# Order of the gathers in the second expert pass, and of the squares in the compression, of a hybrid decoder layer

## What was changed

In the second expert pass the semaphores of the dots grow from 12 to 20 (`DS`). After the first twelve pairs GpSimd also begins the dots of the next eight tokens; from then on, when a batch is released, it begins the four rows of the batch three ahead and then the four dots of the batch five ahead, where it had alternated dots and rows of the batch three ahead. In the compression ScalarE makes the squares ahead of the moves.

```diff
@@ compress_stage
         @block.scalar
         def _(act):
+            for g, (at, m) in enumerate(sets):
+                for n in range(at, at + m):
+                    last = nc.scalar.activation(squares[n], Z[:, tiles[n], :], ACT.Square)
+                last.then_inc(q_squared, 1)
             for e in range(2):
                 for kv in range(2):
                     for odd in range(2):
...
             last.then_inc(moved, 1)
-            for g, (at, m) in enumerate(sets):
-                for n in range(at, at + m):
-                    last = nc.scalar.activation(squares[n], Z[:, tiles[n], :], ACT.Square)
-                last.then_inc(q_squared, 1)
@@ experts_stage
-        d_got = k.sems(ctx, *[f"d_got{e}" for e in range(SLOTS)])
+        DS = SLOTS + 2 * BT
+        d_got = k.sems(ctx, *[f"d_got{e}" for e in range(DS)])
...
-                                             bass.IndirectOffsetOnAxis(f.place[:, s:s + 1], 0)).then_inc(d_got[s % SLOTS], 16)
+                                             bass.IndirectOffsetOnAxis(f.place[:, s:s + 1], 0)).then_inc(d_got[s % DS], 16)
...
             for s in range(SLOTS):
                 fetch_dots(s)
                 fetch_rows(s)
+            for s in range(SLOTS, DS):
+                fetch_dots(s)
             for b in range(NB - SLOTS // BT):
                 pool.wait_ge(summed, 2 * b + 2)
                 for i in range(BT):
-                    fetch_dots(b * BT + SLOTS + i)
                     fetch_rows(b * BT + SLOTS + i)
+                for i in range(BT):
+                    if b * BT + DS + i < TX:
+                        fetch_dots(b * BT + DS + i)
...
-                        act.wait_ge(d_got[s % SLOTS], 16 * (s // SLOTS + 1))
+                        act.wait_ge(d_got[s % DS], 16 * (s // DS + 1))
```

## What the kernel has to compute

```python
def peer_ffn(h, lp):
    def block(hb):
        ...
        e = i1 * N_KEYS + i2
        gate = jax.nn.softmax(cv, -1)
        act = jax.nn.gelu(jnp.einsum('td,thkd->thk', hb, lp['peer_u'][e]).astype(jnp.float32))
        return jnp.einsum('thk,thkd->td', (gate * act).astype(hb.dtype), lp['peer_v'][e])

def nsa_project(zn, pos, lp):
    ...
    qn = rmsnorm(q, lp['q_norm'])
    qr = rope(qn, pos)
    ...

def compress(kv_raw, lp):
    ...
    part = jnp.einsum('csekd,ersdf->crekf', chunks, w1)
    hid = part[0:nc, 0]
    for r in range(1, CMP_RATIO):
        hid = hid + part[r:r + nc, r]
    ...
    hid = jax.nn.gelu(hid + pe_bias[None, :, None, :])
    out = jnp.einsum('nekf,efd->nekd', hid, lp['cmp_w2'])
    kc = rmsnorm(out[:, 0], lp['k_norm'][0])
    return kc, out[:, 1], jnp.arange(nc) * CMP_STRIDE + CMP_BLOCK - 1
```

## Baseline

| | |
|---|---|
| median of 3 runs | 3174.7 us (3160.8 to 3177.0) |
| profiled execution: time, span | 3185.55 us, 3183.7 us |
| granted TensorE clock, mean of the span | 0.903 |
| busy TensorE, VectorE, ScalarE, GpSimd | 2701.7, 1464.0, 1027.6, 867.5 us |
| gathers of dots, of rows | 320 and 320; GpSimd busy 352.9 and 363.9 us |

### Its profile

One profiled execution on the slowest core, in us unless ns is written; L12 is line 12 of the kernel. 1 busy time (PEld: TensorE's weight loads), 2 busy tenths in 40 slices (PEclk: granted clock), 3 DMA queues, 4 the chain that ended last, 5 costly groups with the idle time before them and its releaser, 6 DMA issues. The chain is left out here.

```text
span 3183.7 us, 52459 instructions
## 1 busy us (share of the span) xinstructions
PE 2701.7 (85%) x20580; PEld 2263.0 (71%) x20580; DVE 1464.0 (46%) x3242; ACT 1027.6 (32%) x1843; POOL 867.5 (27%) x782
## 2 busy tenths in 40 slices
PE   5974776698975698699999878799999899999968
PEld 5973775587754697699999878566676666766648
DVE  3254442423644423339999855333443434444442
ACT  2012110122431120214444466434443444444431
POOL 0000000000000000001111444566677676776710
PEclk8987997798676799899999999899999999999989
DMA  2200000332201221125555444888999898988932
GB/s 100 83 28 6 4 8 30 109 104 74 78 1 45 67 66 67 40 87 186 187 183 185 155 166 160 317 296 288 313 319 321 308 317 278 320 320 309 317 113 71
DMA packets 206156, 511.49 MB, mean 161 GB/s; under 512 B 31986, under 2 KB 99058, under 8 KB 204338
## 3 DMA queue, kind: packets, MB, share of 16 engines
q1 hardware_dynamic: 149618, 340.46, 31.8%
q0 software_dynamic: 56320, 167.98, 15.0%
HBM read 463.91 MB, written 48.56 MB: 161 GB/s over the span
## 5 line engine op out<-in xcount | busy, mean ns | idle before, releaser
L2052 POOL TENSOR_TENSOR wide<-wide,sif 128x2048 f32<-128x2048 f32 (+1 forms) x10 | 50.9, 5086 | 1749.5 <-DVE wide L2168 1749.5
L2302 POOL DMA_INDIRECT dots<-dots,place x320 | 352.9, 1103 | 246.0 <-PE ps L2356 98.7
L2306 POOL DMA_INDIRECT v_row<-in_peer_v,expert x320 | 363.9, 1137 | 97.6 <-issue 97.6
L1917 PE MATMUL ps<-h_hi,u_hi 128*128 128x320 f32 x1024 | 321.2, 314 | 10.2 <-DVE u_lo L2074 10.2
L2328 PE MATMUL ps<-h_hi,u_hi 128*128 128x256 f32 x1024 | 302.4, 295 | 23.4 <-DVE u_lo L2432 11.4
L1917 PE MATMUL ps<-h_lo,u_hi 128*128 128x320 f32 x1024 | 317.1, 310 | 0.0
L1917 PE MATMUL ps<-h_hi,u_lo 128*128 128x320 f32 x1024 | 316.8, 309 | 0.0
L2328 PE MATMUL ps<-h_hi,u_lo 128*128 128x256 f32 x1024 | 294.4, 288 | 21.9 <-issue 21.7
L2328 PE MATMUL ps<-h_lo,u_hi 128*128 128x256 f32 x1024 | 293.8, 287 | 13.6 <-issue 13.0
L2328 PEld LDWEIGHTS ps<-h_hi,u_hi 128*128 128x128 f32 x1024 | 198.2, 194 | 108.7 <-issue 92.0
L2437 DVE TENSOR_TENSOR v_lo<-v_raw,v_hi 128x1024 fp32r<-128x1024 f32 x128 | 157.0, 1227 | 243.5 <-ACT v_hi L2386 140.6
(11 more groups left out here) (466 smaller groups left out, 5463.5 us busy)
## 6 DMA issues: line engine op xcount, KB each, us to landing
u_raw<-in_peer_u SPq DMA_DIRECT2D x256, 512.0 KB
v_raw<-in_peer_v SPq DMA_DIRECT2D x128, 512.0 KB
dots<-dots SPq DMA_DIRECT2D x128, 160.0 KB, 1.8
g<-gate_matrix SPq DMA_DIRECT2D x32, 512.0 KB
wt<-in_w_in SPq DMA_DIRECT2D x24, 512.0 KB, 3.6
pages<-in_cmp_pages SPq DMA_DIRECT2D x64, 128.0 KB, 2.0
kv_pages<-in_sel_pages SPq DMA_DIRECT2D x64, 128.0 KB, 2.1
wt<-in_w_zg SPq DMA_DIRECT2D x16, 512.0 KB, 3.6
```

The lines of the kernel that those rows point to most:

```text
L1917: mm = nc.tensor.matmul(k.bank(j % 2, TX), lhs, r[:, c, TD:T], start=c == 0 and p == 0, stop=c == KD - 1 and p == 2)
L2052: nc.gpsimd.tensor_tensor(hot4, hot4, which, ALU.mult).then_inc(numbered, 1)
L2302: nc.gpsimd.indirect_dma_start(dots[:, s:s + 1], None, dots_flat, bass.IndirectOffsetOnAxis(f.place[:, s:s + 1], 0)).then_inc(d_got[s % SL ...
L2306: nc.gpsimd.indirect_dma_start(v_row(s), None, v_rows, bass.IndirectOffsetOnAxis(f.expert[:, s:s + 1], 0)).then_inc(v_got[s % SLOTS], 16)
```

## A guess before measuring

TensorE was taken to set the pace in the second expert pass (busy 369.93 of 400 us). 5.24 us in the compression plus 0 to 4 us in the pass, taken as 6 us off, gave 3168 us, range 3140 to 3190.

## Measured

The edit cost 0.55% of the run time.

| | before | after |
|---|---|---|
| median of 28 runs each | 3163.46 us (3146.68 to 3184.91) | 3181.8 us (3161.53 to 3214.29) |
| profiled execution | 3185.55 us | 3172.14 us |
| granted TensorE clock of the profiled span | 0.903 | 0.908 |

The ratio after to before is 1.0055, 95% interval 1.0032 to 1.0078: slower by some 17 us. The medians come from runs made side by side; that of before is lower than the one shown ahead of the prediction. Runs more than 1.5% above the fastest of their kernel count in the medians and not in the ratios. The runs of before spread by 38 us and those of after by 53 us, and the two profiled executions lie at the wrong ends of that: of before the slowest, of after one in the faster third. What is read from this pair alone is therefore the order of events and single durations, not the loss.

What follows compares the result with a forecast made beforehand.

Steps and rivals of the forecast that it cites:

- The step that failed: Second expert pass: GpSimd, with 98.7 us of slack, issues eight gathers a batch in either order; no cost was priced.
- The strongest other side: Second expert pass: four back-to-back row gathers crowd out expert-matrix loads; 20 to 25 us, about 3193 us; slower had chance 0.17.
- One reading of the prediction: Start of second expert pass: despite eight extra dots, batch 3's last row is still the thirty-second gather issued.
- Dots further ahead: Second expert pass: fetching dots earlier wins at most about 4 us, since ScalarE waited only 4.0 us for them.
- Squares first: Compression: with squares ahead of the moves, TensorE's first sum begins about 5.24 us earlier.
- The moves that now follow the squares: Compression: eight moves of 5.24 us, needed only by the first compression matmul, stay hidden behind sum, reciprocal and spreads.

## Afterwards

### Why the prediction was wrong

**The outcome.** A time 6 us below that of before was forecast, with no change as the likeliest outcome; measured was 0.55% more (interval 0.32 to 0.78%), 3181.8 us against 3163.5. The value lay inside the range given; the direction was missed.

**The main cause: the four row gathers of a batch begun back to back as soon as the batch is released, where dots and rows had alternated.** The cleanest comparison keeps everything of the change but this order: with the dots two batches ahead and the squares first, but dots and rows alternating, the time was 0.9998 of that of before (0.9968 to 1.0029), with the four rows first 1.0055 (1.0032 to 1.0078). Three more kernels with the rows first and the dots further ahead were slower than before: by 0.79% with the extra gathers moved away from the start, by 0.66% with a third buffer for the second expert matrix, by 0.60% with half of each row. Three more that alternate were not: squares first alone 0.9987, three buffers 0.9987, half rows 0.9990. Two pairs among these, which differ in the order and the dots' lead, lie 0.8 and 0.7% apart, 25 and 22 us (their medians 21 and 14 us).

Two things about this cause are not settled. With the dots no further ahead the order cost 0.26% (0.00 to 0.52), less than with them ahead and not clear of nothing, so that the lead may add to it. With four dots ahead of the four rows, which are still back to back, the time was 1.0019 (0.9977 to 1.0061), so that the place of the rows in the moment of release may matter and not their being together.

**The step that failed** is the sentence that GpSimd, having 98.7 us of slack, keeps issuing eight gathers a batch in either order, from which the order was priced at nothing. Its gathers did keep their cost, and GpSimd its slack (97.9 us after). But the order reached TensorE by a way that the rows of waits do not list. In place of nothing it cost about 17 us (14 to 25 in the pairs).

**The strongest other side came near the time and was wrong in its path.** It said that four rows back to back crowd out the loads of the second expert matrix, for which ScalarE already waited 44.5 us, and gave 20 to 25 us for it, a time of 3193 us. Those loads did land later (5.26 us against 4.73). But the 44.5 us, which grew to 59.2, were misread: they are ScalarE's waits for TensorE to free a buffer, whose semaphore came 0.08 us before they ended, and the tiles had landed 8 us (median) before they were taken, in the kernel before and in the changed one. A third buffer for these tiles accordingly left the cost of the order as it was, and so did taking half the bytes off the gathers, after which the tiles landed within 3.8 us. That its 20 to 25 us are near the measured loss is luck.

**The start of the pass** looked like the cause in the two traces (19 us behind in the seventh step, with eight more gathers in a row on GpSimd) and was not: with these eight gathers kept and the rows alternating the time was that of before, and with them moved away and the rows together it was not. Even in the two traces the changed kernel was only 5.7 us behind in the last step of the pass. One reading of the prediction was wrong here without effect: behind the eight extra gathers the last row of the fourth batch is the thirty-sixth gather issued, and not still the thirty-second, but GpSimd was done with the eight some 6 us before the release that this batch waits for.

**What was right.** Dots further ahead won nothing, as only 4.0 us of waits were there to win. Squares first moved the compression by 2.7 us in the trace, not the 5.24 forecast: the first sum came to wait for the rotation table, a load that the forecast left out. The time with squares first alone, 0.9987 (0.9953 to 1.0021), cannot show so little. The moves that now follow the squares stayed hidden, as forecast.

**What stays open: how the order reaches TensorE.** It is not by data that land late: behind the first tiles of the pass no tile of an expert matrix is waited for, and no gathered row is seen to hold TensorE up by more than 1.4 us in any trace. The traces give a hint. In the five of kernels that begin with the rows TensorE spent on average some 72 us of the pass in intervals of 0.70 us between instructions that wait for nothing, and 105 us at the lower clock; in the five that alternate, some 62 and 94 us; the pass took 1052 and 1043 us. Each spreads by 7 to 30 us within its five, one execution was traced of each kernel, and these ten executions taken whole do not show the loss (3168.4 and 3167.5 us on average), so this is not shown. The traced execution with four dots ahead of the four rows lies with those that alternate (1039 us, 98 us at the lower clock). The mean granted clock of the runs that count in the ratios agrees: 0.9047 to 0.9056 in the kernels that begin with the rows, 0.9058 to 0.9080 in those that alternate; 0.002 of 3170 us is 6 us of TensorE's progress, a third of the loss. A lower clock can as well be what follows from TensorE's idle time as its cause.

### What to carry to other kernels

An engine with slack still sets when its transfers begin, and here reordering them had a price that no list of waits showed; where the engine that sets the pace hardly waits for data, "earlier" has little to win, and a small price decides. A wait whose releaser is inferred is not yet a wait for that releaser: compare when the load landed with when it was used before building a theory on it. Where that cannot be read, give the wait another buffer and see whether the cost goes. With runs that spread by 1.2 to 1.7%, a loss of 0.5% is found by kernels in pairs, one order against the other on the same chip, and not in one pair of traces.

### What the runs showed of the hardware

In this kernel TensorE has stretches in which it begins one instruction every 0.70 us, within groups of matmuls that wait for no semaphore. In the second expert pass they come back about every 62 us, mostly with every third packet of the instruction queue (before, 155 packets and 2.54 MB, 16.4 KB each), mostly some 100 and 195 instructions behind it, and sum to 53 to 83 us of this pass; the longest stand at its start, up to some 24 us. The Trainium skill, "Runtime: NRT & Kernel Launch", section "Instruction fetch mechanics", says that a sequencer fetches its instructions in blocks of 16 KiB over a DMA queue of its own, and that the cost of a block boundary is mostly hidden. The size agrees with the packets of the trace; that the stretches are waits for instructions is a guess that no run tested, and they did not shrink clearly when a quarter of the DMA traffic was gone.

Gathers of 128 rows of 4 KB landed 5.86 us after their issue where four were begun back to back and 4.97 us where they alternated with gathers of dots; on GpSimd a gather took 1.1 us in either order.

Half of the gathered bytes, some 75 GB/s less through the DMA engines (304 GB/s before, 228 with half rows alternating), changed the time by nothing that could be measured (0.9990, 0.9959 to 1.0021). So what the DMA engines' share of 0.87 of the pass cost is at most some 13 us, the lower end of that interval.
